# Chain semaphores cleared per pair, two token copies behind the start of the packed inverse, two state products behind column-tiled products

### What is the reference?

```python
h = _rmsnorm(x, norm_mix_g)
proj = h @ w_in
p_rwkv, p_ret = proj[..., :RWKV_PROJ], proj[..., RWKV_PROJ:]
...
def _wkv_step(S, inp):
    r, w, k, v, kk, b = inp
    sa = jnp.einsum('bhvk,bhk->bhv', S, -kk)
    S = S * w[:, :, None, :] + sa[..., :, None] * b[:, :, None, :] + v[..., :, None] * k[:, :, None, :]
    y = jnp.einsum('bhvk,bhk->bhv', S, r)
    return S, y
...
x = x + jnp.concatenate([y_a, y_b], axis=-1) @ w_out
x = x + _hier_moe(_rmsnorm(x, norm_ffn_g), ...)
```

### What does the change do?

The chain semaphores of VectorE, ScalarE and GpSimd are cleared at the head of each pair of the loop (on VectorE and ScalarE also before the last part, which stands behind the loop), and the waits on them inside a pair go by constants instead of sums with the loop's register. In the plan, `cv` (two copies of the last rows of the v tile) stands behind `u0`, which moves one part ahead; `rs0` moves from the g tile to the vr tile, between `j4` and `tb`; `rs1` moves to the vr tile behind `j5`; `as` takes the place of `rs0`. The order of the bank SB follows.

```diff
-    "SB": [..., "ds2", "tv", "tb", "tk", "ts", "bs", "gg", "rs0", "rs1", "as", "us"],
+    "SB": [..., "ds2", "tv", "rs0", "tb", "tk", "ts", "rs1", "bs", "gg", "as", "us"],
...
-    "q": "@v ax am cv -va | u0 | us0 | k1 i1 | zs1 | j1 pd | ds1 | k2 i2",
+    "q": "@v ax am -va u0 | cv us0 | | k1 i1 | zs1 | j1 pd | ds1 | k2 i2",
     "kr": "@q | rqa j2 zs2 | | rqb k3 i3 | ds2 | j3 | tv | k4 i4",
-    "vr": "@kr | rka j4 tb | tk | rkb k5 i5 -pr | ts vt | j5 | tkk -pw |",
-    "g": "@vr r0 sc bs | tvv a0 gg | rs0 | s0 rt1 | rs1 oo | r1 rt2 as | ms | a1 us",
+    "vr": "@kr | rka j4 rs0 tb | tk | rkb k5 i5 -pr | ts vt | j5 rs1 | tkk -pw |",
+    "g": "@vr r0 sc bs | tvv a0 gg | as | s0 rt1 | oo | r1 rt2 | ms | a1 us",
...
             with dve.Fori(1, PAIRS) as p:
-                n[0], n[1] = n0 + (p - 1) * sum(VCHAIN), 0
+                dve.sem_clear(vchain)
+                n[0], n[1] = 0, 0
                 pair(p, True, True)
-            n[0], n[1] = n0 + (PAIRS - 1) * sum(VCHAIN), 0
+            dve.sem_clear(vchain)
+            n[0], n[1] = 0, 0
             pair(PAIRS, False, True)
...
             with pool.Fori(1, PAIRS) as p:
-                n[0], n[1] = PCHAIN[0] + (p - 1) * sum(PCHAIN), 0
+                pool.sem_clear(pchain)
+                n[0], n[1] = 0, 0
                 pair(p, True, True)
```

More of the change, by code:

```diff
@@ L44 @@
 }
-VCHAIN = [92, 21]
 ECHAIN = 23
-PCHAIN = [9, 0]
-ACHAIN = [50, 4]
 NE, NG, EG = 32, 4, 8
@@ L1304, in pair @@
                         step(p - it[2], it[1])
-            n_setup = n[1]
             pair(0, True, False)
-            assert n[1] - n_setup == ACHAIN[0], n[1] - n_setup
-            n0 = n[1]
             with act.Fori(1, PAIRS) as p:
-                n[0], n[1] = n0 + (p - 1) * sum(ACHAIN), 0
+                act.sem_clear(achain)
+                n[0], n[1] = 0, 0
                 pair(p, True, True)
-                assert n[1] == sum(ACHAIN), n[1]
-            n[0], n[1] = n0 + (PAIRS - 1) * sum(ACHAIN), 0
+            act.sem_clear(achain)
+            n[0], n[1] = 0, 0
             pair(PAIRS, False, True)
-            assert n[1] == ACHAIN[1] + 1
-            n[0], n[1] = n0 + (PAIRS - 1) * sum(ACHAIN) + ACHAIN[1] + 1, 0
+            n[0], n[1] = n[1], 0
             for g in range(4):
@@ L1745, in pair @@
                         step(p - it[2], it[1])
-            n_setup = n[1]
             pair(0, True, False)
-            assert n[1] - n_setup == VCHAIN[0] + 13, n[1] - n_setup
-            n0 = n[1]
             with dve.Fori(1, PAIRS) as p:
-                n[0], n[1] = n0 + (p - 1) * sum(VCHAIN), 0
+                dve.sem_clear(vchain)
+                n[0], n[1] = 0, 0
                 pair(p, True, True)
-                assert n[1] == sum(VCHAIN), n[1]
-            n[0], n[1] = n0 + (PAIRS - 1) * sum(VCHAIN), 0
+            dve.sem_clear(vchain)
+            n[0], n[1] = 0, 0
             pair(PAIRS, False, True)
-            assert n[1] == VCHAIN[1], n[1]
-            n[0], n[1] = n0 + (PAIRS - 1) * sum(VCHAIN) + VCHAIN[1], 0
+            n[0], n[1] = n[1], 0
             dve.wait_ge(out_done["S"], 32 * PAIRS)
@@ L2009, in _ @@
             pair(0, True, False)
-            assert n[1] == PCHAIN[0], n[1]
             with pool.Fori(1, PAIRS) as p:
-                n[0], n[1] = PCHAIN[0] + (p - 1) * sum(PCHAIN), 0
+                pool.sem_clear(pchain)
+                n[0], n[1] = 0, 0
                 pair(p, True, True)
-                assert n[1] == sum(PCHAIN), n[1]
-            n[0], n[1] = PCHAIN[0] + (PAIRS - 1) * sum(PCHAIN), 0
-            pair(PAIRS, False, True)
             pool.wait_ge(sem("shift_kept"), NL + 3 * PAIRS)
```

### Where does the old version spend its time?

One profiled execution on the slowest core, in us unless ns is written; L12 is line 12 of the kernel. 1 busy time (PEld: TensorE's weight loads), 2 busy tenths in 40 slices (PEclk: granted clock), 3 DMA queues, 4 the chain that ended last, 5 costly groups with the idle time before them and its releaser, 6 DMA issues.

```text
span 1898.7 us, 25843 instructions
## 1 busy us (share of the span) xinstructions
PE 1561.7 (82%) x8958; PEld 895.0 (47%) x8958; DVE 627.1 (33%) x1260; ACT 274.5 (14%) x592; POOL 62.2 (3%) x95
## 2 busy tenths in 40 slices
PE   8999999999999999999996674866758567576565
PEld 4676766666666666666763131321313223122121
DVE  6746565656464646520031010110101101020014
ACT  2222222222222222201012000000000000000002
POOL 1000000000000000000000000000000000000000
PEclk9999999999999999999998787877878778787878
DMA  7323232323232323267379999999999999999996
GB/s 286 111 92 109 87 107 84 114 82 119 82 119 82 119 82 119 75 223 285 133 321 426 428 427 428 429 428 429 427 429 427 429 429 427 430 427 430 427 407 241
DMA packets 71935, 510.61 MB, mean 269 GB/s; under 512 B 20496, under 2 KB 23696, under 8 KB 37808
## 3 DMA queue, kind: packets, MB, share of 16 engines
q1 hardware_dynamic: 71808, 509.60, 66.4%
q0 software_dynamic: 48, 0.12, 0.0%
HBM read 499.87 MB, written 9.82 MB: 268 GB/s over the span
## 4 chain that ended last, share of the span: by engine, by line
PE 53%; DMA 34%; DVE 7%; issue 3%; SPq 1%; DVEq 0%; ACT 0%; ACTq 0%
DMA arena<-w_up 22%; PE ps_PJ L720 20%; DMA arena<-w_down 12%; PE ps_C L1064 8%; DVE arena L1420 7%; PE ps_PJ L918 7%; SPq L559 1%; PE ps_C L1115 1%; PE ps_SB L1115 1%; PE ps_YB L1115 1%; PE ps_C L788 1%; PE ps_RT L1115 1%; PE ps_SB L757 1%; PE ps_C L797 1%; PE ps_RT L893 1%
## 5 line engine op out<-in xcount | busy, mean ns | idle before, releaser
L720 PE MATMUL ps_PJ<-arena 128*128 128x320 f32 x1792 | 540.7, 437 | 0.0
L1064 PE MATMUL ps_C<-arena 128*32 128x512 f32 x2048 | 284.2, 718 | 180.5 <-DMA arena<-w_gate 112.6
L720 PEld LDWEIGHTS ps_PJ<-arena 128*128 128x128 f32 x1792 | 323.7, 190 | 125.4 <-issue 23.9
L1420 DVE TENSOR_TENSOR arena<-arena,ps_PJ 128x512 f32<-128x512 f32 (+2 forms) x112 | 73.6, 657 | 612.6 <-PE ps_PJ L1018 493.4
L1064 PEld LDWEIGHTS ps_C<-arena 128*32 128x32 f32 x2048 | 79.0, 129 | 378.8 <-issue 376.4
L1420 DVE TENSOR_TENSOR arena<-arena 128x320 f32<-128x320 f32 (+11 forms) x310 | 161.4, 521 | 62.6 <-ACTq L421 25.7
L1147 ACT ACTIVATE arena<-ps_C 128x128 f32<-128x128 f32 (+3 forms) x68 | 27.4, 403 | 924.3 <-PE ps_C L1064 532.2
L918 PE MATMUL ps_PJ<-arena 128*128 128x320 f32 x512 | 142.5, 433 | 1.0 <-DVEq L421 1.0
L1147 ACT ACTIVATE arena<-arena 128x320 f32<-128x320 f32 (+11 forms) x206 | 97.9, 475 | 268.6 <-DVEq L421 88.2
L918 PEld LDWEIGHTS ps_PJ<-arena 128*128 128x128 f32 x512 | 95.7, 190 | 40.5 <-issue 4.0
L1115 PE MATMUL ps_C<-arena 128*32 128x512 f32 x224 | 41.5, 821 | 81.3 <-DMA arena<-w_down 80.4
(11 more groups left out here) (182 smaller groups left out, 1189.1 us busy)
## 6 DMA issues: line engine op xcount, KB each, us to landing
arena<-w_down SPq DMA_DIRECT2D x64, 2048.0 KB, 21.0
arena<-w_gate SPq DMA_DIRECT2D x61, 2048.0 KB, 21.1
arena<-w_up SPq DMA_DIRECT2D x61, 2048.0 KB, 20.1
arena<-win SPq DMA_DIRECT2D x59, 1024.0 KB, 4.8
arena<-w_out SPq DMA_DIRECT2D x16, 1024.0 KB, 7.7
arena<-w_gate SPq DMA_DIRECT2D x6, 1024.0 KB, 7.9
arena<-xT SPq DMA_DIRECT2D x8, 640.0 KB, 7.8
arena<-s_ret SPq DMA_DIRECT2D x8, 512.0 KB, 3.9
```

The lines of the kernel that those rows point to most:

```text
L720: last = mm(pj(j)[:, 0:T], wt[j % NSLOT][:, kt, :], hT[:, kt, :], start=kt == 0, stop=kt == KT - 1)
L1064: last = mm((GB, UB)[u][h * CAP:(h + 1) * CAP, :], xg[:, kt, h * CAP:(h + 1) * CAP], w[h](k), start=kt == 0, stop=kt == KT - 1)
L1420: ins = build(*args)
```

### What were the times without the change?

| | us |
|---|---|
| median of three | 1900.24 (1899.46 to 1901.64) |
| the profiled execution, its own time | 1900.5 |
| its span in the profile | 1898.7 |
| PE busy (share) | 1561.7 (82%) |
| DVE busy | 627.1 (33%) |
| ACT busy | 274.5 (14%) |
| POOL busy | 62.2 (3%) |

### What was expected?

TensorE was taken to bound the eight pairs from about 0 to 850 us. Terms -6.8 - 4 + 8 - 2.6 gave about -5.5 us, 1894.7 us; predicted 1894.5 us, range 1886 to 1902.

### What happened to the run time?

New time over old: 0.9935, so faster.

The changed kernel takes 1887.89 us (median of four, 1887.62 to 1889.19) against 1900.89 us for the kernel before on the same chip: a ratio of 0.9935, 95% interval 0.9923 to 0.9947, or 13.0 us less. It is faster by 0.65%, clear of the noise, and inside the range, near its low end.

A forecast was written before the change was run, and what follows sets the result against it.

The forecast's parts named there:

- the loop's head: Head of VectorE's loop: half of the second state product's 0.75 us wait goes, 2.6 us less over seven loops.
- the inverse: Packed inverse, started ahead of two token copies: most of two TensorE waits goes, 0.85 us a pair, 6.8 us.
- the state products: Joining two groups to j4 and j5 gains 3 to 5 us; tb waiting for rs0's evictions costs 8 us.
- The way to the other side: Stall before tb 1.5 us, clear lengthens loop head, inverse waits one step later: about 1904 us; slower had 0.12.

### Why was the forecast right, and which of its terms were not?

The main cause of the 13.0 us is VectorE's loop. Before, its body had 374 instructions, 111 more than after, nearly all the difference being one register sum per wait on the chain semaphore. From the backward branch to the next instruction VectorE then stood still for 2.8 to 3.2 us; with 263 instructions it stands 0.26 to 0.30 us. TensorE waits for the first operation behind the branch. It has other products to do for a part of that time, and so lost about 0.95 us in each of the six passes that the branch enters. The seventh, the first one, is entered from above and lost nothing. The clears alone, with no work moved, took 7.4 us off (1892.68 against 1900.11 us). And 111 idle instructions put back into the changed kernel's loop, with clears and constants kept, brought the 3 us back and made it 9.5 us slower (1897.38 us); about two thirds of that is lost at the loop's head, the rest at a stop inside the loop.

- **The sum: right in sign, short in size.** Four terms, -6.8 us for the inverse, -4 and +8 for the state products and -2.6 for the loop's head, gave about -5.5 us, and 1894.5 us as the likeliest time; 1887.89 us were measured, inside 1886 to 1902. In the traces the seven passes of the loop give -5.8 us at its head and -0.6 behind it, -6.0 for the inverse and +1.0 for the state products. So the loop's head and the balance of the state products make up the difference.
- **The loop's head: mis-sized, and its reason was wrong.** The prediction counted 2.6 us, half of TensorE's wait of 0.75 us in seven passes, because "Waits on constants need no register sums, but the branch stays". The traces show that the sums cost next to nothing: each takes 0.04 us and starts some 0.02 us after its operation, beside it. They cost by their number, through the branch. The trace of the kernel before held a hint: ScalarE's loop of 200 instructions stood only 0.2 us behind its branch there. The queue that brings instructions moved 50 packets with the long loop, 20 with the short one, and 50 again with the short one filled up to 374; the 30 more come five to a pass in the six passes that the branch enters, where the short loop has none. The Trainium skill, page "Runtime: NRT & Kernel Launch", section "Instruction fetch mechanics", says that a taken branch whose target lies outside the two pages of instructions held must fetch it first. This case's trace agrees, by these packets.
- **The inverse: right.** 6.8 us, 0.85 a pair, were forecast for starting it ahead of two copies. In the changed kernel the stretch from `va`, the last product ahead of the inverse, to `i1` is 1.08 us shorter and `i1` to `i2` 0.23 longer, so 0.85 us a pair, the forecast number. That it fits to the digit is partly luck: with the clears alone, with no copy moved, `va` to `i1` is 0.13 us shorter already. Alone in the kernel before, the earlier start brought only 4.9 us: there VectorE stopped for 0.40 us just ahead of the moved copies, and 0.59 us were given back one step later. So the clears alone, the inverse alone and the state products alone (-7.4, -4.9, +1.4) add up to -10.9 and not to -13.0.
- **The state products: both terms the right way, their balance too dark.** Forecast were 8 us lost in the wait of `tb` for the read-out of `rs0`, and 3 to 5 us gained by joining the column-tiled groups: 4 us lost in all. The wait is 0.86 us a pair, not 1.0. With `rs0` one tile earlier, where a projection part covers the read-out, a pair takes 0.93 us less and the kernel 6.7 us less. Together the moves cost 0.14 us a pair (1.81 - 1.67), so the joining gives 0.93 - 0.14, about 0.8 us, where I had 0.38 to 0.6. With the moves of the state products alone the kernel took 1901.47 against 1900.11 us, no clear change. The 0.38 us were worked out from the way out of a column-tiled group alone, four projection products in 1.27 us instead of 1.08; the way in was a guess. Page "TensorEngine Tiling (Array Packing)" of the Trainium skill, section "Key Properties", says that a change of tiling mode drains TensorE. The 1.27 us instead of 1.08 fit that. How the 0.8 us split between the ways in and out was not tried.
- **The way to the other side.** The prediction reached 1904 us with a stall of 1.5 us before `tb`, a clear that lengthens the loop's head, and an inverse that finds its next wait one step later. Only the last came, at 0.23 us; the stall was 0.86 us, and the clear itself takes 0.05 us.

What stays open: where between 263 and 374 instructions the stop begins, and whether another place of the loop among VectorE's instructions would change that. In every kernel here the same number of VectorE's instructions stands ahead of the loop, so of the loop's start and its length only the length differs between these runs.

### What carries over to other kernels?

Count the instructions of a loop's body on each engine, register sums for waits among them: they run beside the work, but a body that is too long pays behind its backward branch, here 2.8 to 3.2 us each time it is taken. Its mark was an "issue" entry of about 3 us in the chain of waits right behind a branch, with packets of the instruction queue in every pass. A first pass, which no branch enters, shows what the head takes without it. A change that only shortens a body can be worth more than one that moves work. When a step is moved to save a change of tiling, leave something between it and the next user of its bank that is as long as the read-out: here one projection part of 1.08 us was worth 6.7 us.

### What did the runs show of the hardware?

- With 374 instructions in the loop, VectorE stood 2.71 to 3.22 us between its backward branch and the next instruction, in four kernels and each time the branch was taken; with 263, 0.26 to 0.30 us, in three kernels. ScalarE, with 200 and with 148, stood 0.2 us in both.
- In the kernel before, the instruction queue moved five packets of 8192 bytes in each of the six passes that the branch enters; in the changed kernel it moved none from 198 to 812 us, where these passes lie.
- Inside a loop VectorE also stopped at one fixed instruction in every pass where nothing was waited for: at the 184th of the body in the kernel with the moved copies alone (0.40 us) and in the changed one (0.21 us, 0.44 in the first pass), at the 56th in the padded one (0.43 to 0.46 us). The 184th is the same place with 374 and with 263 instructions. What operation stands there differs, and the stop counts when it is one that TensorE waits for.
